# Feed-forward products of a two-block model: weight tiles become the stationary operand, 128 tokens move past them, and the row norm's root lies along the free dimension

## The chip, the cores and the metric

One core of one Trainium2 chip runs the whole program. The metric is the device time of that core in microseconds (us). Engines are named as in the profile: PE is the matmul engine (TensorE), PEld its weight load, DVE the vector engine, ACT the scalar engine, POOL GpSimd, SP the engine that issues most of the DMAs. Everything is float32.

## The reference, cut to what matters

Two transformer-like blocks follow each other on 256 tokens of width 1024. The first has four half feed-forward layers (f0 to f3), two mixers and two gated inputs; the second has attention and a mixture of experts and is not touched. The changed part is this, four times, with D = 1024 and D_FF = 2816:

```python
def rmsnorm(x, g):
    y = x * lax.rsqrt(jnp.mean(x * x, axis=-1, keepdims=True) + EPS)
    return y * g

def swiglu(h, w1, w3, w2):
    return (jax.nn.silu(h @ w1) * (h @ w3)) @ w2

def half_ffn(x, g, w1, w3, w2):
    return x + 0.5 * swiglu(rmsnorm(x, g), w1, w3, w2)
```

## The kernel before

The state x lies in SBUF transposed: `XC` has features on the 128 partitions (8 tiles) and tokens along the free dimension; `H` is the same layout, times the norm's gain. The norm's root is applied late, after the first product, because the root of a token is a common factor of its row.

**Products.** Both products of a layer are done by Strassen's scheme in its Winograd form: tokens in two halves (t = 0, 1), contraction and columns in halves as well, so that one 2x2x2 block product takes seven products instead of eight. The quadrants of a result are called "11", "12", "21", "22" (token half, column half).

**Going up** (`up`, line 884): the 1408 columns of a half are done in `PAIRS` of 512, 512 and 384 columns, first for w1, then for w3, so six groups g = 0 to 5. In a group seven products (called xa, y, xb, z7, xc, xd, z4) have four matmuls each; a matmul has 128 tokens of `H`, or of a sum of token blocks `XS`, as its stationary operand (128x128) and 512 or 384 weight columns moving. Its result has tokens on the partitions and hidden features along the free dimension. The float32 matmul is two MATMUL and two LDWEIGHTS records in the trace. The order of PE in group g is p1 (xa of g), p3 (xd of g-1), p2 (y), p4 (z4 of g-1), p6 (xb), p7 (z7), p5 (xc).

**DVE and ACT beside it.** For each group DVE makes four differences of weight quarters, t1 to t4 (into `TA`, `TB` and in place in the ring), which xc, xb, z7 and z4 wait for (`p5`, `p6`, `p7`, `p4`). ACT copies xa, xb and xc out of PSUM (`copied`, line 3405), DVE adds y, z7 and z4 to the copies (`add`, line 2308). An even group is w1's: ACT makes silu of the result times the token's root, which is a scalar of each partition, `RC` (`silu`, line 3413). An odd group is w3's: DVE multiplies result, root and silu in one instruction (`hidden`, line 2315).

**Turns.** The product with w2 needs the hidden features on the partitions. So after each odd group PE turns the four quadrants by transposes against the identity (`turn_quadrant`, line 938: four transposes of 128x128 for 512 columns, three for 384; `turn` is line 685), and ACT copies them into `HT` (`turned`).

**Going down** (`down`, line 1005): six steps j of two 128-row tiles (the last has one), seven products n = 1 to 7 each with one matmul for each tile: stationary 128x128 of `HT` or of a sum of quarters, moving 512 columns of w2. DVE makes sums and differences in the same way (d1 to d4, `hidden_quarters`). At the end DVE adds the products up to the four quadrants of the output (`c_out`), PE turns each (`turn_output`, four transposes each) and DVE adds the half of it to `XC` (`add_x`).

**The root.** `column_sum` (line 951) sums the squares with ones as the moving operand, one column for each token half; ACT makes a logarithm and an exponential of these two columns (`column_root`).

**What sets the order.** Every engine goes through its own list in order; semaphores tie them. Weights come through a ring of 12 slots of 1 MB, filled in order by SP (`load`, line 4038). A used slot is given back by the next matmul or transpose that has no other signal to give: `mm` and `turn` take the last entry of the list `held` (lines 680 and 689), one slot for each instruction. The last entries of a feed-forward layer are four slots, which the transposes of the output quadrants "22" and "12" give back. After f0, f1 and f2 PE goes on with matmuls of 32 stationary columns for `ada_w` (the modulation), after f3 with the gate's product.

The same seven products stand in the mixers and in the attention of the second block (`seven`, line 762, `product`): for the parts whose result is wanted transposed, the weights are stationary (128x128) and 128 tokens move. In both forms the products, the additions and their order are as in the feed-forward layers.

Of the kernel before, what the change touches and what calls it, by code (L numbers as in the profile page):

```python
# [9 lines left out]
ALU = mybir.AluOpType  # L10
# [3 lines left out]
P = 128  # L14
# [166 lines left out]
def two_blocks(nc, T, out):  # L181

    with ExitStack() as ctx:
# [121 lines left out]
        RC = area(19072, 2)  # L305
# [366 lines left out]
        def _(pe):  # L672
# [202 lines left out]
            def feed_forward(f):  # L875
# [62 lines left out]
                def turn_quadrant(q, g, b):  # L938

                    if q == "12":  # L940
                        emptied(pe, f"{pre}xd{g}")
                    else:
                        pe.wait_ge(sig("hid"), 3 * (3 * f + g // 2) + ("11", "22", "21").index(q) + 1)
                    fill(f"{pre}t{q}{g}", b)
                    count = PAIRS[g // 2][1] // P
                    for j in range(count):
                        turn(bank[b][:, j * P:(j + 1) * P], SG[:, QUAD[q], j * P:(j + 1) * P],
                             full[b] if j == count - 1 else None)

                def column_sum():  # L950
# [19 lines left out]
                for g in range(6):  # L970
# [6 lines left out]
                    if g > 0 and g % 2 == 0:  # L977
                        turn_quadrant("22", g - 1, TT[1])
# [3278 lines left out]
```

## Time and profile before

| | |
|---|---|
| median of 3 runs | 2676.83 us (2676.19 to 2676.96) |
| the profiled execution, its own time | 2673.82 us |
| its span in the trace | 2672.0 us |
| granted clock of PE, mean | 0.963 |
| PE busy | 92% of the span |
| DVE busy | 40% |
| ACT busy | 17% |
| the four feed-forward layers | about 12 to 222, 350 to 557, 595 to 802 and 970 to 1179 us of the span |

The span is the time between the first and the last thing that the trace has; the execution's own time has 1.8 us more, and the median of the runs is 3.0 us above that. Busy shares are means over stages with different limits, so the sections below look at stretches.

### The profile page before, as it was taken

The numbers are of one execution on the slowest core, as the hardware profiler recorded it, in microseconds if no ns is written. First come the engines' busy times: TensorE is split into PE (matmuls) and PEld (weight loads), VectorE is DVE, ScalarE is ACT, GpSimd is POOL, SyncE is SP. The second block draws the span as 40 slices with busy tenths as digits, with TensorE's granted clock in tenths as the row PEclk, the third lists the DMA queues.
The fourth block names the chain that finished last, engine by engine and source line by source line (L and its number), as shares of the span: only waits on it lengthen the run. The fifth ranks groups of instructions, "written<-read, shape, count | busy, mean of one in ns | idle before, by whom it ended". The sixth has DMA issues, their size and how long they took to land.

```text
span 2672.0 us, 27990 instructions
## 1 busy us (share of the span) xinstructions
PE 2455.9 (92%) x11251; PEld 1391.7 (52%) x11251; DVE 1066.1 (40%) x1763; ACT 463.3 (17%) x909; POOL 55.2 (2%) x73
## 2 busy tenths in 40 slices
PE   9999999999999999999999999989889998565657
PEld 5446754464548864559876643333335764221213
DVE  6455554555566654556335632111113252010102
ACT  1101411011113312112223420000002231000001
POOL 0000000000000000012001000000000000000000
PEclk9999999999999999999999999999999999777878
DMA  8457754563459554567422269999998339999998
GB/s 287 143 219 264 275 218 144 218 235 127 172 206 307 197 205 157 205 186 175 150 81 91 91 256 413 428 428 429 428 427 279 110 111 350 429 428 428 428 428 341
DMA packets 215709, 701.07 MB, mean 262 GB/s; under 512 B 14425, under 2 KB 124217, under 8 KB 189945
## 3 DMA queue, kind: packets, MB, share of 16 engines
q1 hardware_dynamic: 208160, 686.72, 67.5%
q10 hardware_dynamic: 5088, 8.33, 1.0%
q0 software_dynamic: 2352, 4.51, 0.8%
q8 instruction: 77, 1.26, 0.2%
q14 instruction: 32, 0.25, 0.0%
HBM read 695.35 MB, written 4.06 MB: 262 GB/s over the span
## 4 chain that ended last, share of the span: by engine, by line
PE 78%; DMA 17%; DVE 3%; issue 1%; ACT 0%; SPq 0%; ACTq 0%; DVEq 0%; POOL 0%
PE bank L678 76%; DMA ring<-moe_w 16%; PE bank L687 2%; DVE AR L2087 1%; DMA ring<-ada_w 1%; DMA ring<-m_w_in 0%; ACT AR L3310 0%; SPq L4048 0%; DVE AR L2090 0%; DMA AR<-vec 0%; DVE AR L2785 0%; DVE AR L3067 0%; DVE H L2090 0%; DVE AR L3182 0%; DVE AR L3066 0%
## 5 line engine op out<-in xcount | busy, mean ns | idle before, releaser
L678 PE MATMUL bank<-ring,AR 128*32 128x512 f32 (+4 forms) x3720 | 920.7, 669 | 168.6 <-DMA ring<-moe_w 161.3
L678 PEld LDWEIGHTS bank<-ring,AR 128*32 128x32 f32 (+2 forms) x3720 | 339.7, 152 | 702.6 <-issue 633.8
L3310 ACT ACTIVATE AR<-bank 128x512 f32<-128x512 f32 (+4 forms) x347 | 184.2, 539 | 1622.2 <-PE bank L678 1078.5
L678 PE MATMUL bank<-AR 128*128 128x512 f32 (+15 forms) x1476 | 397.2, 445 | 18.9 <-DVE AR L3162 7.2
L678 PE MATMUL bank<-H,ring 128*128 128x256 f32 (+3 forms) x2096 | 407.5, 358 | 1.8 <-DVE H L2090 0.8
L678 PE MATMUL bank<-ring,H 128*32 128x512 f32 (+3 forms) x1376 | 373.2, 514 | 2.8 <-DMA ring<-ada_w 1.8
L678 PEld LDWEIGHTS bank<-H,ring 128*128 128x128 f32 (+1 forms) x2096 | 342.3, 188 | 60.6 <-issue 21.7
L2087 DVE TENSOR_TENSOR AR<-AR,bank 128x512 f32<-128x512 f32 (+2 forms) x204 | 124.4, 620 | 578.8 <-PE bank L678 578.0
L678 PEld LDWEIGHTS bank<-AR 128*128 128x128 f32 (+7 forms) x1476 | 206.1, 185 | 160.2 <-issue 128.4
L678 PEld LDWEIGHTS bank<-ring,H 128*128 128x128 f32 (+1 forms) x1376 | 197.6, 168 | 151.4 <-issue 117.7
L2087 DVE TENSOR_TENSOR SX<-ring 128x1024 f32<-128x1024 f32 (+3 forms) x64 | 97.6, 1525 | 290.1 <-PE bank L678 263.4
L678 PE MATMUL bank<-SX,AR 128*128 128x512 f32 (+5 forms) x424 | 150.7, 513 | 2.5 <-ACT SX L3310 2.2
L3310 ACT ACTIVATE AR<-AR 128x512 f32<-128x512 f32 (+7 forms) x174 | 101.4, 613 | 228.7 <-DVE AR L2087 157.2
L2087 DVE TENSOR_TENSOR H<-H,bank 128x512 f32<-128x512 f32 x56 | 38.6, 689 | 209.0 <-PE bank L678 209.0
L687 PEld LDWEIGHTS bank<-cst,AR 128*128 128x128 f32 (+2 forms) x629 | 72.3, 141 | 83.4 <-issue 53.2
L687 PE MATMUL bank<-cst,AR 128*128 128x128 f32 (+2 forms) x629 | 99.3, 280 | 10.4 <-DVE AR L2087 7.2
L678 PEld LDWEIGHTS bank<-SX,AR 128*128 128x128 f32 (+2 forms) x424 | 70.5, 179 | 62.2 <-issue 48.6
L2087 DVE TENSOR_TENSOR ring<-ring 128x1024 f32<-128x1024 f32 (+3 forms) x64 | 97.3, 1520 | 13.1 <-DMA ring<-m_w_in 12.6
L2087 DVE TENSOR_TENSOR AR<-AR 128x256 f32<-128x256 f32 (+8 forms) x186 | 93.5, 531 | 20.2 <-ACT AR L3310 18.0
L2087 DVE TENSOR_TENSOR ring<-ring,AR 128x1024 f32<-128x1024 f32 (+3 forms) x48 | 77.4, 1619 | 5.0 <-PE bank L678 5.0
L2087 DVE TENSOR_TENSOR AR<-ring,SX 128x1024 f32<-128x1024 f32 (+3 forms) x48 | 77.7, 1619 | 0.1
L3310 ACT ACTIVATE AR<-bank,AR 128x512 f32<-128x512 f32 (+3 forms) x96 | 51.6, 557 | 99.2 <-PE bank L678 52.3
(154 smaller groups left out, 1135.0 us busy)
## 6 DMA issues: line engine op xcount, KB each, us to landing
ring<-moe_w SPq DMA_DIRECT2D x164, 2048.0 KB, 18.0
ring<-ffn_w SPq DMA_DIRECT2D x104, 1024.0 KB, 9.6
ring<-ada_w SPq DMA_DIRECT2D x48, 1024.0 KB, 7.4
ring<-moe_w SPq DMA_DIRECT2D x36, 1024.0 KB, 6.1
ring<-m_w_in SPq DMA_DIRECT2D x26, 1024.0 KB, 11.9
ring<-ffn_w SPq DMA_DIRECT2D x32, 768.0 KB, 7.6
ring<-even_w_in SPq DMA_DIRECT2D x24, 1024.0 KB, 7.6
AR<-moe_w SPq DMA_DIRECT2D x18, 512.0 KB, 7.2
```

Source lines behind the costliest of these rows:

```text
L678: ins = pe.matmul(o, lhsT, rhs, start=start, stop=stop, skip_group_check=True)
L687: ins = pe.transpose(o, src, ident[0:n, 0:n])
L2087: return dve.tensor_tensor(o, a, b, op)
L3310: return act.activation(o, i, func, **kw)
```

## The change

All products of the feed-forward layers take the weights as the stationary operand (128x128) and 128 tokens as the moving one. A matmul of 512 columns becomes four, one of 384 becomes three. Results of the way up then have hidden features on the partitions and tokens along the free dimension, 128 tokens for each tile of 128 features, which is the layout that the way down reads. `turn_quadrant` and `turn_output` go, with ACT's `turned`. The output quadrants are added to `XC` straight from `SG`. The root is now a row that is the same on all partitions (`ROW_ROOT`), made from a sum with ones as the stationary operand; it can't be a scalar of the partition any more, so the multiplications with it are DVE instructions of their own: `scaled` (before the silu, in even groups) and `rooted` (the silu times the root, for the odd groups), and `hidden` becomes a plain product that writes into `HT`.

```diff
@@ up @@
-                    for k in range(4):
-                        if name == "xa" and g == 0:
-                            pe.wait_ge(h_ready, first + k + 1)
-                        mm(bank[b][:, 0:n], left(k), right[:, k * n:(k + 1) * n], start and k == 0, k == 3,
-                           full[b] if k == 3 else None)
+                    for j in range(n // P):
+                        for k in range(4):
+                            if name == "xa" and g == 0 and j == 0:
+                                pe.wait_ge(h_ready, first + k + 1)
+                            mm(bank[b][:, j * P:(j + 1) * P], right[:, k * n + j * P:k * n + (j + 1) * P], left(k),
+                               start and k == 0 and j == 0, k == 3, full[b] if k == 3 and j == n // P - 1 else None)
@@ column_sum becomes row_sum @@
-                    for t in range(2):
-                        for k in range(2):
-                            mm(bank[b][:, t:t + 1], squared(name)[0][:, k, t * P:(t + 1) * P], ones[:, 0:1],
-                               t == 0 and k == 0, k == 1, full[b] if t == 1 and k == 1 else None)
+                    for k in range(2):
+                        mm(bank[b][:, 0:S], ones, squared(name)[0][:, k, :], k == 0, k == 1, full[b] if k == 1 else None)
@@ PE, every group; the same calls go behind group 5 @@
-                    if g > 0 and g % 2 == 0:
-                        turn_quadrant("22", g - 1, TT[1])
...
-                    if g > 0 and g % 2 == 0:
-                        turn_quadrant("12", g - 1, TT[0])
...
-                    if g > 0 and g % 2 == 0:
-                        turn_quadrant("21", g - 1, TT[1])
-                    if g % 2:
-                        turn_quadrant("11", g, TT[0])
@@ down @@
-                        if n in (1, 2) and j % 2 == 0:
-                            emptied(pe, f"{pre}t{'11' if n == 1 else '12'}{j + 1}")
+                        if n == 1 and j % 2 == 0:
+                            pe.wait_ge(sig("hid"), hid_count(f, "h", "11", j // 2))
+                        if n == 2 and j % 2 == 0:
+                            emptied(pe, f"{pre}xd{j + 1}")
...
-                            mm(bank[b][:, :], left, right, j == 0 and k == 0, j == 5 and end, signal)
+                            for m in range(4):
+                                mm(bank[b][:, m * P:(m + 1) * P], right[:, m * P:(m + 1) * P], left,
+                                   j == 0 and k == 0 and m == 0, j == 5 and end, signal if m == 3 else None)
@@ end of the layer on PE @@
-                turn_output("11", TT[0])
                 down(4, (4, 5))
                 down(5, (4, 5))
-                turn_output("21", place[1])
                 down(3, (4, 5))
                 for j in (4, 5):
                     held.extend(s for s, _ in loaded[f, "down", j])
-                turn_output("22", 1)
-                turn_output("12", 2)
-
+                pe.wait_ge(sig("c_out"), 4 * f + 4)
@@ DVE @@
+                def scaled(q, g):
...
+                    name, part = LAST[q]
                     emptied(dve, f"{pre}{name}{g}")
...
+                    o = features_by_tile(PART[:, part, 0:n])
+                    tt(o, o, row_root(t, n), ALU.mult).then_inc(sig("hid"), 1)
...
+                def rooted(q, g):
...
+                    dve.wait_ge(sig("silu"), silu_count(f, q, g // 2))
+                    o = features_by_tile(SG[:, QUAD[q], 0:n])
+                    steps[0] += 1
+                    tt(o, o, row_root(t, n), ALU.mult).then_inc(dve_step, 1)
+                    rooted_at[q] = steps[0]
...
                 for g in range(6):
                     if g:
+                        if g % 2 == 0:
+                            rooted("22", g - 1)
+                            rooted("12", g - 1)
                         t1(g)
                         second(g - 1)
                         t3(g)
                         t2(g)
-                        if g % 2 == 0:
-                            hidden("12", g - 1)
+                        (scaled if g % 2 else hidden)("12", g - 1)
+                        rooted(*(("11", g) if g % 2 else ("21", g - 1)))
                     add("y", 0, "xa", g)
                     if g % 2:
-                        if g == 1:
-                            rstd(f"ffn{f}")
                         hidden("11", g)
+                    elif g:
+                        scaled("11", g)
                     t4(g)
+                    if g == 0:
+                        rstd(f"ffn{f}")
+                        scaled("11", 0)
@@ add_x @@
-                    b = filled(dve, f"{pre}x{q}")
+                    dve.wait_ge(sig("c_out"), 4 * f + ("11", "21", "22", "12").index(q) + 1)
...
-                    stt(xs, halves(b, P), 0.5, xs, ALU.mult, ALU.add).then_inc(x_ready, 1)
+                    stt(xs, features_by_tile(SG[:, QUAD[q], :]), 0.5, xs, ALU.mult, ALU.add).then_inc(x_ready, 1)
```

`features_by_tile` views 512 columns as four tiles of 128; `row_root(t, n)` is the 128 roots of a token half, repeated over the tiles. On ACT the silu has no scale any more, `turned` goes, and `root_of_rows` takes a logarithm and an exponential of 256 columns instead of two.

## Rows read from the trace of the kernel before

**Rows 1.** The page: engines' busy shares, and the chain that ended last.

```profile
PE 2455.9 (92%) x11251; PEld 1391.7 (52%) x11251; DVE 1066.1 (40%) x1763; ACT 463.3 (17%) x909; POOL 55.2 (2%) x73
...
PE 78%; DMA 17%; DVE 3%; issue 1%; ACT 0%; SPq 0%; ACTq 0%; DVEq 0%; POOL 0%
```

**Rows 2.** Busy us (records) by stretch, PE's granted clock, DMA share: f0, f1.

```profile
12.00:220.00 208.00, 204.87 (x556) 99.25 (x557) 116.31 (x131) 30.23 (x55) 4.62 (x8) 1.00 0.56 201
343.00:553.00 210.00, 210.00 (x580) 104.48 (x579) 114.00 (x127) 30.33 (x51) 0.00 (x0) 1.00 0.49 178
```

**Rows 3.** The chain in order of time: start, length, what; f1.

```profile
461.31 18.06 PE bank L678 x56
...
497.02 49.78 PE bank L678 x116
```

**Rows 4.** The timeline of PE in the first mixer of layer 1: start, length, what.

```profile
861.79 3.73 PE L678 MATMUL bank<-H,ring 128*128 128x128 f32 x32
...
899.31 3.74 PE L678 MATMUL bank<-H,ring 128*128 128x128 f32 x32
```

**Rows 5.** The timeline of PE in f1, around two groups of turns.

```profile
388.95 0.60 PE L687 MATMUL bank<-cst,AR 128*128 128x128 f32 x4
389.39 3.60 PE L678 MATMUL bank<-SX,AR 128*128 128x512 f32 x8
...
479.21 0.49 PE L687 MATMUL bank<-cst,AR 128*128 128x128 f32 x3
479.54 2.75 PE L678 MATMUL bank<-SX,AR 128*128 128x384 f32 x8
```

**Rows 6.** The timeline at the end of f0, all engines.

```profile
221.28 0.60 PE L687 MATMUL bank<-cst,AR 128*128 128x128 f32 x4
221.48 0.69 DVE L2087 TENSOR_TENSOR AR<-AR,bank 128x512 f32<-128x512 f32 x1 [1.00 <-PE bank L678]
...
222.22 0.66 PE L687 MATMUL bank<-cst,AR 128*128 128x128 f32 x4 [0.34 <-DVE AR L2087]
222.58 22.85 SPq L4038 DMA_DIRECT2D ring<-m_w_in  x10
222.81 3.64 PE L678 MATMUL bank<-ring,H 128*32 128x512 f32 x32
```

**Rows 7.** The chain in order of time, after f0.

```profile
228.60 10.80 DMA ring<-m_w_in
```

**Rows 8.** The timeline at the ends of f1, f2 and f3.

```profile
556.77 3.64 PE L678 MATMUL bank<-ring,H 128*32 128x512 f32 x32
...
804.34 1.42 DVE L2087 TENSOR_TENSOR AR<-AR 128x512 f32<-128x512 f32 x2 [0.62 <-ACT AR L3310]
805.89 1.13 PE L678 MATMUL bank<-AR,cst 128*128 128x256 f32 x4
...
1183.15 4.15 PE L678 MATMUL bank<-H,ring 128*128 128x256 f32 x18 [0.84 <-DVE H L2090]
```

**Rows 9.** The timeline of f0, start of its first group.

```profile
22.22 3.67 PE L678 MATMUL bank<-AR 128*128 128x512 f32 x8 [3.13 <-issue]
```

**Rows 10.** The timeline of f1 in group g = 3: DVE's work behind xc.

```profile
418.48 2.29 DVE L2087 TENSOR_TENSOR SX<-ring 128x2048 f32<-128x2048 f32 x1 [9.73 <-PE bank L678]
420.69 0.68 DVE L2087 TENSOR_TENSOR AR<-AR,bank 128x512 f32<-128x512 f32 x1
...
423.49 2.29 DVE L2087 TENSOR_TENSOR AR<-ring,SX 128x2048 f32<-128x2048 f32 x1
...
431.91 3.60 PE L678 MATMUL bank<-AR 128*128 128x512 f32 x8
```

**Rows 11.** The timeline of f1: the column sum.

```profile
367.46 0.95 PE L678 MATMUL bank<-cst,AR 128*128 128x1 f32 x8
```

**Rows 12.** Groups of instructions by shape, whole kernel: count, busy us, mean ns.

```profile
L678 PEld LDWEIGHTS bank<-H,ring 128*128 128x128 f32 x2032 | 340.4, 191 | 56.7 <-issue 18.6 <-DVE H L2090 1.2 <-DVE H L2812 1.0
...
L678 PE MATMUL bank<-H,ring 128*128 128x128 f32 x576 | 68.3, 275 | 0.0
```

More of the change, by code:

```diff
@@ L304, in two_blocks, with features_by_tile, row_root, hid_count @@
         TA, TB = SX[:, :], area(14336, SLOT)
-        RC = area(19072, 2)
+        ROW_ROOT = area(11264, S)
+        def features_by_tile(v):
+            return v.rearrange("p (j n) -> p j n", n=P)
+        def row_root(t, n):
+            return ROW_ROOT[:, t * P:(t + 1) * P].unsqueeze(1).to_broadcast([P, n // P, P])
+        HID_ORDER = ("s11.0", "s22.0", "h11.0", "s21.0", "h22.0", "s11.1", "h21.0", "s22.1", "h11.1", "s21.1", "h22.1",
+                     "s11.2", "h21.1", "s22.2", "h11.2", "s21.2", "h22.2", "h21.2")
+        def hid_count(f, kind, q, pair):
+            return 18 * f + HID_ORDER.index(f"{kind}{q}.{pair}") + 1
+        def silu_count(f, q, pair):
+            return 12 * f + 4 * pair + ("11", "22", "12", "21").index(q) + 1
         def hidden_sums(j):
@@ L936, in p4, with row_sum @@
                     held.extend(s for s, _ in loaded[f, "up", g])
[L938 to L950, printed above, removed]
+                def row_sum():
                     name, b = f"ffn{f}", TT[0]
@@ L1057, in feed_forward @@
                         down(n, (j,))
-                def turn_output(q, b):
-                    pe.wait_ge(sig("c_out"), 4 * f + ("11", "21", "22", "12").index(q) + 1)
-                    fill(f"{pre}x{q}", b, counted=False)
-                    for k in range(4):
-                        turn(bank[b][:, k * P:(k + 1) * P], SG[:, QUAD[q], k * P:(k + 1) * P], full[b] if k == 3 else None)
                 down(1, (4, 5))
@@ L2322, in hidden @@
                         return
-                    name, part, at = {"11": ("y", 0, 1), "22": ("z7", 2, 2), "21": ("z4", 1, 3)}[q]
+                    name, part = LAST[q]
                     emptied(dve, f"{pre}{name}{g}")
-                    dve.wait_ge(sig("silu"), 3 * (3 * f + g // 2) + at)
-                    stt(SG[:, QUAD[q], 0:n], PART[:, part, 0:n], RC[:, t:t + 1], SG[:, QUAD[q], 0:n],
-                        ALU.mult, ALU.mult).then_inc(sig("hid"), 1)
+                    o = features_by_tile(PART[:, part, 0:n])
@@ new lines, in hidden @@
+                def hidden(q, g):
+                    at, n = PAIRS[g // 2]
+                    o = HT[:, QUAD[q], at:at + n]
+                    dve.wait_ge(dve_step, rooted_at[q])
+                    if q == "12":
+                        b = filled(dve, f"{pre}xd{g}")
+                        tt(o, bank[b][:, 0:n], SG[:, 2, 0:n], ALU.mult).then_inc(free[b], 1)
+                        return
+                    name, part = LAST[q]
+                    emptied(dve, f"{pre}{name}{g}")
+                    tt(o, PART[:, part, 0:n], SG[:, QUAD[q], 0:n], ALU.mult).then_inc(sig("hid"), 1)
@@ L2346, in second @@
                     add("z7", 2, "xc", g)
-                    if g % 2:
-                        hidden("22", g)
+                    (hidden if g % 2 else scaled)("22", g)
                 def third(g):
                     add("z4", 1, "xb", g)
-                    if g % 2:
-                        hidden("21", g)
+                    (hidden if g % 2 else scaled)("21", g)
                 for g in range(6):
                     if g:
+                        if g % 2 == 0:
+                            rooted("22", g - 1)
+                            rooted("12", g - 1)
                         t1(g)
@@ L2442, in decay_sum @@
                     tt(o, o, DECAY2[h], ALU.add).then_inc(sig("dt_made"), 1)
+                rooted("22", 5)
+                rooted("12", 5)
                 d1(0)
@@ L2448, in feed_forward @@
                 hidden("12", 5)
+                rooted("21", 5)
                 hidden_quarters(0)
@@ L3407, in copied @@
                     if g > 0:
-                        act.wait_ge(sig("silu") if g % 2 else sig("hid"), 3 * (3 * k + (g - 1) // 2) + (1, 3, 2)[part])
+                        q, pair = ("11", "21", "22")[part], (g - 1) // 2
+                        if g % 2:
+                            act.wait_ge(sig("silu"), silu_count(k, q, pair))
+                        else:
+                            act.wait_ge(sig("hid"), hid_count(k, "h", q, pair))
                     n = PAIRS[g // 2][1]
@@ L3444, in feed_forward @@
                         silu("21", g - 1)
-                    elif g:
-                        turned("22", g - 1)
+                    copied("xb", 1, g)
+                    if g and g % 2 == 0:
                         silu("11", g)
-                    copied("xb", 1, g)
-                    if g % 2:
-                        turned("11", g)
-                    elif g:
-                        turned("12", g - 1)
-                        turned("21", g - 1)
                     copied("xc", 2, g)
                     if g == 0:
-                        column_root()
+                        root_of_rows()
                         silu("11", 0)
@@ L3465, in feed_forward @@
                             square_tiles("even_c", n, 1)
-                turned("22", 5)
-                turned("12", 5)
-                turned("21", 5)
                 logs()
```

39 lines of the change are left out of this document (15 added, 24 removed).

## The prediction, made before the change was run

> **What bounds the kernel now.** I read four views in this order. First the page: PE is busy 92% of the span and the chain that ended last lies on PE for 78% of it, on DMA for 17%, on DVE for 3% [rows 1]. That is a mean over unlike stages, so next the stretches: in f1 PE is busy for all of 210 us, DVE for 114, ACT for 30, the DMA engines for 49%, and the granted clock is 1.00, which is 2.4 GHz [rows 2]; f0 differs by 3.1 us of idle PE at its start [rows 2, 9]. So a feed-forward layer costs what PE's instructions cost, one behind the other, and the question is what the new form of the same products costs per column. The third view gives today's price, the fourth the new form's, since the mixers already use it.
>
> Today's price: 116 MATMUL records of 512 columns take 49.78 us, 429.2 ns each; 56 records of 384 take 18.06 us, 322.5 ns each [rows 3]. That is 0.838 and 0.840 ns a column.
>
> The new form's price: in the mixer of layer 1 three whole projections lie between the two rows, each 112 records of 128 columns with a weight tile stationary, and they start 37.52 us apart: 37.52 / 336 = 111.7 ns a record, or 0.872 ns a column [rows 4]. A projection has weights from the ring and from `SX`, and moving operands from `H` and from `AR`, as the feed-forward layers will. I take this pitch for all of them.
>
> **Products.** A layer has 6 groups of 7 x 4 matmuls (112 of 512 columns, 56 of 384) and 77 matmuls of 512 on the way down, two records each. Before: 378 x 0.4292 + 112 x 0.3225 = 198.4 us. After: (112 x 4 + 56 x 3 + 77 x 4) x 2 = 1848 records x 0.1117 = 206.4 us. That is +8.0 us a layer, +32.0 us in all. In f0 the first two products (16 records) lie ahead of an idle of 3.1 us that DVE's differences end [rows 9]; their +0.3 us is absorbed there. So +31.7.
>
> **Turns.** Start to start, a group of four turns keeps PE 0.44 us (389.39 - 388.95), one of three 0.33 [rows 5]. A layer has 8 of the first kind and 4 of the second between its products: 4.8 us. They are on the path, for PE has no idle time there [rows 2]. The turns of the output quadrants "11" and "21" stand between products too: 0.9 us. In all -4 x 5.7 = -22.7 us.
>
> **The end of a layer.** "22" is turned while PE would wait for quadrant "12" anyhow (221.28 to 222.22); then "12" takes until 222.81 [rows 6]. Without them PE is ready at 222.2, 0.59 us earlier, and what is late next decides. After f1 it is PE, whose `ada_w` matmuls follow at once [rows 8]: -0.6. After f2 the same matmuls end just as DVE's sum of squares is done (804.34 + 1.42 against 805.89), and after f3 the gate's product waits 0.84 us for DVE's `H` [rows 8]; DVE's chain from quadrant "12" gains only what `add_x` waited for the turn, some 0.15 us by the turn that ended after 222.81: -0.15 each. After f0 it is a DMA. The four slots of the last two steps are given back by instructions of PE, the oldest slot last, and SP waits for that one: today by the first turn of "12", and SP issues 0.36 us behind its start [rows 6]. In the changed kernel no turn is left, so the first four `ada_w` matmuls give them back, each 3.64 / 16 = 0.23 us: 222.22 + 0.91 + 0.25 = 223.4 instead of 222.6. PE then waits 10.8 us for just these loads [rows 7], so f0's end is +0.8, not -0.6. Sum of the four: 0.8 - 0.6 - 0.15 - 0.15 = -0.1.
>
> **The root.** Eight records of one column (0.95 us long) become four of 256, for which the nearest row, the mixer's sum of squares, has 1.13 [rows 8, 11]: +0.2 a layer, +0.8. The longer logarithm and DVE's wait for the root at the end of the first group are covered, see below.
>
> **DVE and ACT: taken at nothing.** DVE gets twelve `scaled` and twelve `rooted` a layer, each like an addition of 512 columns (0.68 us) [rows 10]: 24 x 0.68 = 16 us on top of 114 in 210 us [rows 2], with the scalar operand's part of `hidden` falling away. The cover is the time between xc of a group and xb of the next: t1 starts at 418.48, t2 ends at 425.8, and xb, which waits for t2, starts at 431.91 [rows 10]: 6.1 us to spare. The change puts at most one `scaled` more ahead of t2 (second quadrant), leaving over 5 us; `rooted` and the other `scaled` stand behind t2 or in DVE's idle time before xc (9.7 us). In the first group DVE now waits for the root before t1: the sum (1.1) and the two ACT steps on 256 columns, some 1 us, plus `scaled` 0.7, so about 3 us of these 6. On the way down `rooted` "21" adds 0.7 to a chain that has as much to spare. ACT loses twelve copies. SP and POOL issue nothing new; more PE time only gives weights longer to arrive. If all of DVE's new work were exposed it would cost 16 us a layer; I take zero, since the nearest row has idle DVE on both sides of it.
>
> **Sum.** 31.7 - 22.7 - 0.1 + 0.8 = **+9.7 us**. Against the profiled execution's own 2673.8 us that is 2683.5; against the median of the runs, which lies 3.0 above it, 2686.5. A measurement of this kernel can tell about 0.2% (5.4 us) from no change; this is 0.36%.
>
> **A rule against the change.** In the trace a load of a 128x128 float32 tile lasts 191 ns, longer than the 111.7 ns from one record to the next, so loads overlap with each other or with products [rows 4, 12]. The Trainium skill ("TensorE: Matmul & The Clock Gate", "Back-to-back issue gap") says that sustained spacing is set by the load and the product together, 81 ns at 128 columns and 131 ns at 512; per column that is 2.5 times as much for the short ones. By that ratio 198 us of products would become some 490. The trace of the mixers speaks against it at this type: 4% a column, not 150%.
>
> **The rivals.**
> (a) Streaming alone sets the pace in these longer runs, with the loads wholly hidden, so that 128 columns cost a quarter of 512: 107.3 ns a record. Then the products cost nothing extra, and the change is 9.7 - 32.0 = -22.3 us: 2654.5, faster. It decides below a pitch of 110.4 ns, where the 9.7 us are used up (9.7 / 7392 records = 1.3 ns). For it: turns and saved copies are real. Against it: the pitch is the same in each of the mixer's three projections to 0.1 ns. 7%.
> (b) The DMA waits of the mixer after f0 absorb what f0 grew by (about 2 us): +7 us, 2684. Against it: those loads are issued only when the layer's last slots are given back [rows 6, 7], so they move along with it. 5%, over half of it within 0.2%.
> (c) DVE comes late once a group, because a `scaled` or `rooted` waits for ACT's silu and holds t1 behind it: five groups x 0.7 x 4 layers = +14, 2700, slower still. For it: DVE is strictly in order, and `rooted` stands right ahead of t1. Against it: that silu is made a group earlier, and 6 us are spare. 10%.
> (d) The weight load sets the pace, one 191 ns load behind another: 1848 x 0.191 = 353 us a layer, +620 in all, about 3290. [...] The changed kernel would do in the feed-forward layers what the mixers don't do in [rows 4]. 2%.
> That the change doesn't do what it says is no case here: every product and turn is written out.
>
> **How the numbers follow.** The forecast has 76%. Its own spread comes from the pitch (0.3 ns either way is 2.2 us), the ends of the layers (all four at -0.6 would be 2.3 us less, all four at +0.8 would be 3.3 us more) and the root (0 to 0.8): 2682 to 2691, and of its 76% I put 7% at a sum under 5.4 us, where it can't be told from no change. The range takes in (b) and the milder half of (c): 2680 to 2694. Outside are (a), (d), the worse half of (c) and sizes missed: two in ten. Faster 7% from (a); same 10% from the forecast's low edge and (b); slower 83% from the rest.
>
> **What would show it.** Right: in the changed profile the feed-forward records are 128 columns at a pitch near 111.7 ns, a group of 512 columns (56 records before, 224 after) lasts 25.0 us instead of 24.0 plus turns, PE stays at 100% in f1 with DVE near 130 us of it, the layers are 2.3 us longer each, and the `m_w_in` wait after f0 starts later relative to the last product. Wrong: a pitch other than that of the mixers; idle time of PE inside a layer released by DVE (t2, t3 or a hidden quarter); a different order of lateness at the ends. The whole forecast fails if the pitch in the layers is under 110.4 ns or the turns held more time than their rows show.

## The result and the profile after

| | before | after |
|---|---|---|
| median of 7 runs each | 2676.83 us | 2688.49 us (2682.47 to 2691.38) |
| ratio | | 1.0041, 95% interval 1.0031 to 1.0051 |
| the profiled execution, its own time | 2673.82 us | 2689.21 us |
| its span | 2672.0 us | 2686.7 us |
| PE, PEld, DVE, ACT busy | 92, 52, 40, 17% | 92, 68, 42, 16% |

One of the seven executions of the kernel before took 5110.45 us; the ratio leaves it out and the median hardly feels it. The change costs 11.7 us by the medians, 0.41% by the ratio. The forecast was +9.7 and 2686.5 us, with 2680 to 2694 as the range: the sign and the size came out. The sum, however, is made of other parts than the forecast's, and the experiments are mostly about that.

The page of the changed kernel, against [rows 1]: five thousand more records on PE, 430 us more of weight loads, 53 us more on DVE, 28 less on ACT.

```profile
PE 2458.6 (92%) x16427; PEld 1819.8 (68%) x16427; DVE 1119.3 (42%) x1859; ACT 435.0 (16%) x861; POOL 53.6 (2%) x73
...
PE 78%; DMA 17%; DVE 3%; issue 1%; ACT 1%; SPq 0%; ACTq 0%; DVEq 0%; POOL 0%
```

Busy us (records) by stretch, the granted clock, DMA share and GB/s, as in [rows 2]: f0, f1, and a stretch of 3 us near the start of f0.

```profile
12.00:224.00 212.00, 208.89 (x1851) 208.34 (x1852) 129.43 (x154) 23.03 (x42) 4.60 (x8) 0.99 0.55 198
347.00:560.00 213.00, 213.00 (x1868) 211.80 (x1867) 127.79 (x150) 23.24 (x39) 0.00 (x0) 1.00 0.50 177
22.30:25.30 3.00, 3.00 (x15) 3.00 (x16) 3.00 (x3) 0.00 (x0) 0.00 (x0) 0.52 1.06 265
```

In f1 PE is still never idle, now with its weight load busy for 211.8 of 213 us beside it, and DVE has 127.8 us where about 130 were foretold. The third line was foretold by nothing: there PE ran at 0.52 of its clock, which is the lower level, 1.2 GHz.

The timeline of PE in f1, from xb of group g = 1 to xb of g = 2, and the sum of squares as a row ([rows 5, 11] before):

```profile
373.41 1.03 PE L699 MATMUL bank<-AR,cst 128*128 128x256 f32 x4
...
388.57 3.74 PE L699 MATMUL bank<-AR 128*128 128x128 f32 x32
...
413.58 3.74 PE L699 MATMUL bank<-AR 128*128 128x128 f32 x32
```

Seven products, 224 records, take 413.58 - 388.57 = 25.01 us: 111.7 ns a record, the mixers' pitch [rows 4], with nothing between the products.

The timeline of DVE in the next group, g = 3, which is the one of [rows 10], and of PE. The piece of 0.69 us at 427.88 is new: the `scaled` that the change puts ahead of t2.

```profile
424.95 2.29 DVE L2077 TENSOR_TENSOR SX<-ring 128x2048 f32<-128x2048 f32 x1 [9.62 <-PE bank L699]
427.17 0.68 DVE L2077 TENSOR_TENSOR AR<-AR,bank 128x512 f32<-128x512 f32 x1
427.88 0.69 DVE L2077 TENSOR_TENSOR AR<-AR 128x512 f32<-128x512 f32 x1
...
430.69 2.28 DVE L2077 TENSOR_TENSOR AR<-ring,SX 128x2048 f32<-128x2048 f32 x1
...
438.60 3.74 PE L699 MATMUL bank<-AR 128*128 128x128 f32 x32
```

t2 ends at 433.0 and xb, which waits for it, starts at 438.60: 5.6 us to spare, where the forecast had "over 5". DVE's new work in f1 is covered.

**Where the time went.** I laid marks of PE in both traces side by side: the start of a layer's first product, the end of its last, the start of the next stage. Up to the first product behind f3 (1183.15 before, [rows 8]; 1195.88 after) the changed kernel is 12.73 us behind:

| stretch | after less before, us | the forecast's term |
|---|---|---|
| the four layers, first product to last product's end, without the clock | 2.43 + 2.47 + 2.26 + 2.58 = +9.74 | +9.8 |
| the clock's fall in f0 (32 records in 5.02 us, not 3.57) | +1.45 | none |
| last product to next stage: f0, f1, f2, f3 | -0.59 -0.59 -0.59 +0.02 = -1.75 | -0.1 with the next line |
| the two mixers that follow f0 and f2 | +1.90 + 1.50 = +3.40 | |
| before f0 | -0.13 | none |

The rest of the program, which the change doesn't touch, adds 1.9 us in these two executions (the spans are 14.64 us apart, 12.73 of them at the mark), and I have no cause for the sum. It isn't a steady shift. At about 1500 us the changed kernel makes up 1.28 us: there the clock of the kernel before was at 0.50 (the stretch below), while at the same instructions, 1511 to 1514 us, the changed kernel's was 1.00. A second profile of the kernel before (experiment 9) gets up to 2.9 us ahead of its first over the same part and ends 0.2 us ahead. So 1.9 us is of the size by which two executions of one kernel differ along the way. By the medians the whole is 11.7.

```profile
1499.00:1502.00 3.00, 3.00 (x16) 1.72 (x16) 1.70 (x5) 2.60 (x6) 0.00 (x0) 0.50 0.01 3
```

The timeline at the end of f0 (all engines; [rows 6] before), and the two waits of the mixers that grew, the second of them new:

```profile
222.35 2.84 PE L699 MATMUL bank<-AR,ring 128*128 128x128 f32 x24
...
225.23 0.69 DVE L2077 TENSOR_TENSOR AR<-AR,bank 128x512 f32<-128x512 f32 x1 [0.67 <-PE bank L699]
...
225.97 3.64 PE L699 MATMUL bank<-ring,H 128*32 128x512 f32 x32 [0.78 <-DVE AR L2077]
...
227.17 25.33 SPq L4045 DMA_DIRECT2D ring<-m_w_in  x11
...
243.72 1.22 DVE L2077 TENSOR_TENSOR ring<-ring 128x1024 f32<-128x1024 f32 x1 [7.93 <-DMA ring<-m_w_in]
...
250.95 3.69 PE L699 MATMUL bank<-ring,H 128*128 128x256 f32 x16 [1.09 <-DVE AR L2089]
...
324.05 3.64 PE L699 MATMUL bank<-ring,H 128*32 128x512 f32 x32 [2.71 <-DMA ring<-ada_w]
...
838.48 2.02 PE L699 MATMUL bank<-AR,SX 128*128 128x128 f32 x16 [1.39 <-ACT AR L3331]
```

The last product ends at 225.0; with no turn to make, PE waits 0.78 us for DVE and goes on, 0.59 us sooner behind the product than before. But the slots now come back by the `ada_w` matmuls, and SP issues `m_w_in` at 227.17, 2.1 us behind the last product instead of 1.3 (222.58 - 221.28). Through DVE's differences of `m_w_in` this reaches PE. The same waits in the trace of before:

```profile
239.53 1.22 DVE L2087 TENSOR_TENSOR ring<-ring 128x1024 f32<-128x1024 f32 x1 [7.17 <-DMA ring<-m_w_in]
...
246.76 3.69 PE L678 MATMUL bank<-ring,H 128*128 128x256 f32 x16 [0.33 <-DVE AR L2099]
...
318.99 3.64 PE L678 MATMUL bank<-ring,H 128*32 128x512 f32 x32 [1.85 <-DMA ring<-ada_w]
```

So PE idled 0.33 and 1.85 us there, and idles 1.09 and 2.71 now, which with 0.20 for a sum of squares is nearly all of the first mixer's +1.90; the new 1.39 is most of the second's +1.50. It never "waits 10.8 us for these loads": the row of the chain [rows 7] is the way of the last-ending dependence, and while that way lay on the DMA, PE had `ada_w` products to do.

### The profile page after: what moved, and what is told of

Its sections match the earlier page's. It is cut to its first block, busy times and chain, and to the rows that moved or that the text cites. A ratio compares the mean times of both kernels' runs of the same rounds, so it can differ in the third digit from the quotient of the medians.

```text
span 2686.7 us, 38311 instructions
## 1 busy us (share of the span) xinstructions
PE 2458.6 (92%) x16427; PEld 1819.8 (68%) x16427; DVE 1119.3 (42%) x1859; ACT 435.0 (16%) x861; POOL 53.6 (2%) x73
## 4 chain that ended last, share of the span: by engine, by line
PE 78%; DMA 17%; DVE 3%; issue 1%; ACT 1%; SPq 0%; ACTq 0%; DVEq 0%; POOL 0%
PE bank L699 76%; DMA ring<-moe_w 15%; PE bank L708 1%; DVE AR L2077 1%; DMA ring<-m_w_in 1%; DMA ring<-ada_w 1%; ACT AR L3331 0%; DVE AR L2080 0%; SPq L4055 0%; DMA AR<-vec 0%; SPq L4045 0%; DVE AR L2806 0%; DVE XC L2083 0%; DVE SX L2077 0%; DVE H L2080 0%
## 5 line engine op out<-in xcount | busy, mean ns | idle before, releaser
L699 PE MATMUL bank<-ring,AR 128*32 128x512 f32 (+2 forms) x2896 | 563.7, 691 | 173.8 <-DMA ring<-moe_w 166.5
L699 PE MATMUL bank<-H,ring 128*128 128x128 f32 (+2 forms) x4208 | 651.8, 316 | 3.3 <-DVE H L2080 1.5
L699 PEld LDWEIGHTS bank<-H,ring 128*128 128x128 f32 (+1 forms) x4208 | 582.5, 190 | 63.1 <-issue 22.5
L699 PE MATMUL bank<-AR,ring 128*128 128x128 f32 (+2 forms) x3664 | 434.0, 278 | 0.0
L699 PEld LDWEIGHTS bank<-AR,ring 128*128 128x128 f32 (+2 forms) x3664 | 419.4, 191 | 4.5 <-issue 1.0
L699 PE MATMUL bank<-AR 128*128 128x128 f32 (+14 forms) x2252 | 401.9, 349 | 19.1 <-DVE AR L3183 7.2
L699 PEld LDWEIGHTS bank<-AR 128*128 128x128 f32 (+6 forms) x2252 | 275.8, 188 | 100.1 <-issue 75.6
L2077 DVE TENSOR_TENSOR AR<-AR 128x512 f32<-128x512 f32 (+8 forms) x306 | 168.6, 575 | 58.9 <-ACT AR L3331 51.8
L699 PE MATMUL bank<-AR,SX 128*128 128x128 f32 x1440 | 172.0, 275 | 1.4 <-ACT AR L3331 1.4
L699 PEld LDWEIGHTS bank<-AR,SX 128*128 128x128 f32 x1440 | 166.3, 192 | 1.6 <-issue 1.6
L2077 DVE TENSOR_TENSOR ring<-ring 128x1024 f32<-128x1024 f32 (+3 forms) x64 | 97.3, 1520 | 15.2 <-DMA ring<-m_w_in 14.7
```

What stands on the lines that cost most here:

```text
L699: ins = pe.matmul(o, lhsT, rhs, start=start, stop=stop, skip_group_check=True)
L2077: return dve.tensor_tensor(o, a, b, op)
```

## The experiments

The theory: the changed kernel is slower by more records at the mixers' pitch (+32) less the turns (-23), and by small waits at the layers' ends. The rivals: not the records' length costs, but something else that the new form brings (which operand is loaded, DVE's new work, the late slots). Ratios are to the kernel before, run on the same chip. Differences to the changed kernel are to its 2688.49 us, which was measured apart from them; its seven executions spread from 2682.47 to 2691.38 us, so a few us between such medians are not clear of noise, and the ratios with their intervals decide.

**1. Short records alone.** The kernel before, tokens still stationary, each product cut into pieces of 128 columns; turns and all else as before.

```diff
-                        mm(bank[b][:, 0:n], left(k), right[:, k * n:(k + 1) * n], ...)
+                        for j in range(n // P):
+                            mm(bank[b][:, j * P:(j + 1) * P], left(k), right[:, k * n + j * P:k * n + (j + 1) * P], ...)
```

> The kernel before, with its 128 tokens still stationary, but every product's 512 or 384 moving columns cut into pieces of 128, each with its own weight load. Turns, the column root and the work of DVE and ACT stay as they are. Theory (the short record is what costs): the pitch is the 111.7 ns of the mixers although the roles of the operands are not swapped, 1848 records a layer, +8.0 us a layer, some +32 us against the kernel before (2709). Rival (the cost comes with the swapped roles or with DVE's new work, not with the length of the records): under +8 us, and a pitch of 107.3 ns.

Measured: 2708.24 against 2676.27 us, +32.0, ratio 1.0115 (1.0099 to 1.0132). The timeline of PE in f1, around a group of turns:

```profile
398.81 3.74 PE L678 MATMUL bank<-ring,AR 128*128 128x128 f32 x32
402.38 0.60 PE L687 MATMUL bank<-cst,AR 128*128 128x128 f32 x4
402.82 3.74 PE L678 MATMUL bank<-SX,AR 128*128 128x128 f32 x32
406.39 3.74 PE L678 MATMUL bank<-ring,H 128*128 128x128 f32 x32
```

406.39 - 402.82 = 3.57 us for 32 records, 111.7 ns, now with the token tile stationary. The price is the record's length and has nothing to do with which operand stands still. The layer f2 with its end takes 830.17 - 615.71 = 214.46 us where it took 802.32 - 595.84 = 206.48: +7.98, the forecast's +8.0.

**2. Records of 256 columns.** As 1, in pieces of 256 (384 is 256 + 128).

```diff
+                        for at in range(0, n, 256):
+                            to = min(at + 256, n)
+                            mm(bank[b][:, at:to], left(k), right[:, k * n + at:k * n + to], ...)
```

> The kernel before with its products cut into pieces of 256 columns (384 into 256 and 128), each with its own weight load, turns and all else as before. Theory (a record takes its columns' time unless its 128x128 weight load is longer, 111.7 ns): the mixers' 215.9 ns for 256 columns, +1.6 us a layer, +6 us against the kernel before. Rival (every further record costs the same 5.9 ns, whatever its length): +2.9 us a layer, +11.5.

Measured: 2685.01 us against 2676.26, +8.8, ratio 1.0031 (1.0019 to 1.0043). That lies between the +6 and the +11.5 of the two expectations, so the pitch has to decide. The timeline of PE in f1, products of 512 and of 384 columns:

```profile
387.52 3.62 PE L678 MATMUL bank<-AR 128*128 128x256 f32 x16
390.97 3.62 PE L678 MATMUL bank<-ring,AR 128*128 128x256 f32 x16
...
469.73 2.79 PE L678 MATMUL bank<-ring,H 128*128 128x256 f32 x16
472.35 2.79 PE L678 MATMUL bank<-ring,AR 128*128 128x256 f32 x16
...
322.57 5.31 PE L678 MATMUL bank<-ring,H 128*32 128x512 f32 x32 [2.45 <-DMA ring<-ada_w]
```

16 records of 256 columns take 3.45 us; by the starts of 31 in a row they are 215.8 ns apart. Eight times 384 take 2.62 us, 327.5 ns each, which is 215.8 + 111.7. So 512 columns cost 429.2 ns in one record, 431.6 in two, 446.8 in four. The price is not the same for each cut: the first halving adds 2.4 ns, the second 15.2. By those pitches a layer grows by 378 x 2.4 + 112 x 5.0 ns = 1.5 us, 5.9 in all, and f1 has grown by just that (355.55 to 563.52, where it was 350.29 to 556.77). The mark behind f3 has 9.7 (1192.86): the rest are two falls of the clock, 1.5 us like that of experiment 9, and 1.9 in the first mixer, where 32 records are busy for 5.31 us instead of 3.64 (last line; the granted clock was 0.50 from 323 to 325). How often they come in unprofiled executions no run shows: the medians' 8.8 is 2.9 above the layers' 5.9, and how much of that is the clock is open.

**3. The turns put back.** The changed kernel with transposes of the identity, which nobody reads, at the places where the turns stood, those of the output included.

```diff
+                    if g > 0 and g % 2 == 0:
+                        idle_turns(count, TT[1])
```

> The changed kernel with transposes of the identity put back on PE where the turns stood (60 a layer, nobody waits for them, ACT copies nothing). Theory: they cost what the rows of the kernel before show, 5.7 us a layer between the products and at most 0.6 at its end, so +23 us (22 to 25) on the changed kernel, about +34 on the kernel before. The first of the two at a layer's end also gives the slots back early, which may take 1 to 2 us off. Rival (turns were partly free, or cost more than their rows): under +18 or over +28.

Measured: 2707.70 us, +19.2 on the changed kernel's 2688.49, ratio to before 1.0113 (1.0096 to 1.013). That is less than the 22 to 25 expected. The timeline of PE:

```profile
400.22 0.60 PE L708 MATMUL bank<-cst 128*128 128x128 f32 x4
400.66 3.74 PE L699 MATMUL bank<-AR,SX 128*128 128x128 f32 x32
...
1216.96 60.19 PE bank L699 x414
```

A group of four holds PE for 0.44 us (400.66 - 400.22), as [rows 5] has it. The last line is of the chain: it starts at the mark behind f3. A layer up to the next stage is 6.27 us longer (f2: 613.55 to 827.98, where the changed kernel has 602.79 to 810.95), which is the forecast's 5.7 and the 0.59 of its end: the turns were worth what their rows said. Three such layers and 5.7 for f3 make 24.5, but at the mark in the last line the kernel is only 1216.96 - 1195.88 = 21.1 us behind the changed one. The 3.4 us between are in the mixers, which are 4.0 us shorter (0.6 us at the start and in f0 go the other way): the turns at a layer's end give the slots back again, and PE's waits of 1.09 and 1.39 us are gone.

**4. DVE's new work taken away.** The changed kernel with the multiplications by the root cut to 8 columns; they leave out the norm's root for all other columns. The routing of the second block then sees other numbers, so this one is read by its marks in the first block.

```diff
-                    o = features_by_tile(PART[:, part, 0:n])
-                    tt(o, o, row_root(t, n), ALU.mult).then_inc(sig("hid"), 1)
+                    o = PART[:, part, 0:8]
+                    tt(o, o, ROW_ROOT[:, 0:8], ALU.mult).then_inc(sig("hid"), 1)
```

> The changed kernel with the multiplication by the root cut to 8 columns wherever it is an instruction of its own from SBUF (nine of the twelve scaled ones, all twelve rooted ones a layer); semaphores and order stay. The other columns go on without the root. DVE loses some 13 us of work a layer. Theory (DVE is covered): no change of PE's times within a layer, 0 us (-1 to +1) against the changed kernel. Rival (DVE's new work is exposed once a group): -3 to -14 us.

Measured: 2686.65 us, ratio 1.0037 (1.0024 to 1.0049), the changed kernel's own being 1.0041. Busy us in f1:

```profile
347.00:560.00 213.00, 213.00 (x1867) 211.86 (x1866) 118.03 (x150) 23.32 (x39) 0.00 (x0) 1.00 0.49 177
```

DVE has 9.8 us less work and PE is as busy as it was; f1 up to the next stage takes 208.27 us (355.62 to 563.89) where the changed kernel takes 208.36. The medians are 1.8 us apart, which the ratios can't tell. So rival (c) falls here, and with it the expectation's rival that DVE's new work is exposed once a group.

**5. Only the way up changed.** The changed kernel, with the way down as before: tokens stationary, 512 columns moving, and the output's turns.

```diff
-                            for m in range(4):
-                                mm(bank[b][:, m * P:(m + 1) * P], right[:, m * P:(m + 1) * P], left, ...)
+                            mm(bank[b][:, :], left, right, j == 0 and k == 0, j == 5 and end, signal)
```

> The changed kernel with the products of the way down in their old form (128 tokens of the hidden features stationary, 512 columns moving) and the output quadrants turned again; the way up stays changed. By the rows: products -2.66 us a layer, the turns of 11 and 21 +0.87, the end of the layer -0.25 to +0.6: about -1.5 a layer, -4 to -8 us on the changed kernel. The wait for the projection weights behind the third layer, which PE newly has, should be gone with the turns that give the slots back early. Rival (the way down gains more by its missing turns than its products cost): faster changed kernel, so this one would be slower than it.

Measured: 2678.11 us, 10.4 less than the changed kernel and more than the 4 to 8 expected, ratio 1.0005 (0.9996 to 1.0015): no difference from before that can be told, and clear of the changed kernel's 1.0031 to 1.0051. The timeline at the same place as above (SP) and the chain's mark:

```profile
224.73 25.30 SPq L4053 DMA_DIRECT2D ring<-m_w_in  x11
...
1187.06 60.19 PE bank L699 x414
```

At the mark it is 8.8 us ahead of the changed kernel: 5.2 in the four layers with their ends and 3.6 in the mixers, where PE's waits of 1.09 and 1.39 us are gone. Layer f2 with its end takes 206.48 us before, 206.94 here and 208.16 in the changed kernel, so the way up adds 0.5 and the way down 1.2. The rows say why: on the way down records grow by 77 x 8 x 0.1117 - 77 x 2 x 0.4292 = +2.7 us a layer, against 0.9 for two turns of outputs and 0.59 at the end. The way up has the other 5.3 us of records, and twelve turns of 4.8 us against them. This is what the sum over a whole layer hid: on the way up the turns nearly pay for the change (0.5 us short), on the way down they don't.

**6. Slots given back earlier.** The changed kernel, with the last four ring slots given back by matmuls of the last two steps as soon as each was read for the last time.

```diff
+                held.extend((lo5, lo4))
                 down(4, (4, 5))
                 down(5, (4, 5))
-                down(3, (4, 5))
-                for j in (4, 5):
-                    held.extend(s for s, _ in loaded[f, "down", j])
+                down(3, (4,))
+                held.extend((hi4,))
+                down(3, (5,))
+                held.extend((hi5,))
```

> The changed kernel; only the order in which a feed-forward layer's last four ring slots are given back is other: the two lower ones by the product n = 4, behind n = 7, the upper one of step 4 within the last product. Theory (behind f0 and f2 the mixers wait for weights whose loads start when these slots come back, later than in the kernel before, since no turn is left to give them back): SP issues the first of them some 8 us ahead of the layer's end, the rest before the next stage has begun; the wait of DVE for m_w_in behind f0 shrinks by 3 to 6 us, the one behind f2 goes for PE (1.4 us): -4 to -7 us against the changed kernel, 2681 to 2684. Rival (the DMA engines' rate sets these waits, or the wait for ada_w in mid mixer takes it up): 0 to -2.

Measured: 2684.00 us, 4.5 less than the changed kernel, ratio 1.0032 (1.002 to 1.0044). The interval overlaps the changed kernel's (1.0031 to 1.0051), so by the medians alone the gain is not clear of noise; the traces have to carry it. SP's queue and PE:

```profile
216.28 31.64 SPq L4049 DMA_DIRECT2D ring<-m_w_in  x11
...
319.96 3.64 PE L699 MATMUL bank<-ring,H 128*32 128x512 f32 x32 [1.07 <-DMA ring<-ada_w]
```

`m_w_in` is issued at 216.28, 10.9 us earlier, PE's waits of 1.09 and 1.39 us are gone and that for `ada_w` is 1.07 instead of 2.71. Together 4.1 us, and the mark lies 5.4 earlier (of that 1.3 because the clock did not fall in this execution). The lengths of the two mixers in all traces in which the clock did not fall there, from the stage behind the layer to the first product of the next, us:

| | first mixer | second mixer |
|---|---|---|
| the kernel before, its repeat (9) | 127.48, 127.09 | 168.06, 168.24 |
| slots late: the changed kernel, 4, 8 | 129.38, 129.37, 127.89 | 169.56, 169.50, 168.60 |
| turns at the layer's end again: 3, 5 | 127.05, 127.34 | 167.94, 167.95 |
| changed, slots early: 6, 11 | 126.42, 127.21 | 168.21, 168.21 |
| before, slots early: 7, 10 | 127.14, 127.25 | 168.03, 168.04 |

Each trace with late slots is longer in both than each of the others, so the late slots are a real part of the cost. Its size is not fixed: over the first profile of the kernel before it is 3.4 us in the changed kernel, 3.3 in experiment 4 and 0.95 in experiment 8, whose slots come back as late.

**7. The same in the kernel before.**

```diff
+                held.extend((lo5, lo4))
                 turn_output("11", TT[0])
...
-                for j in (4, 5):
-                    held.extend(s for s, _ in loaded[f, "down", j])
+                held.extend((hi5, hi4))
```

> The kernel before with the last four ring slots of a feed-forward layer given back early as in the run above (the lower two by the turns of quadrant 11 and the products behind them, the upper ones by the turns of quadrant 22). Theory: the wait for m_w_in behind f0 (10.8 us in the chain) shrinks by 3 to 5 us; behind f2 nothing is to gain: -3 to -5 us against the kernel before, 2672 to 2674, faster than both kernels. Rival: 0, taken up by the wait for ada_w later in the mixer. The clock in f0's first wait: 1.00, as in the kernel before, since the records ahead of it are long.

Measured: 2675.97 us against 2676.26, ratio 0.9995 (0.9986 to 1.0004): nothing. A miss. I had read [rows 7] as time that PE loses. PE there idles for 0.33 us, so there was next to nothing to win. In the trace PE's wait for `ada_w` fell too, from 1.85 to 1.20 us, but the first mixer is only 0.34 us shorter and f1 0.35 us longer. The clock, expected at 1.00 in f0's first wait, fell there. That the late slots cost only once they pass the slack that the `ada_w` products give fits both kernels, but no run varied the slack.

**8. PE kept at work before the fall of the clock.** The changed kernel, with ten products that nobody reads in the wait ahead of f0's third product.

```diff
+                    if g == 0 and f == 0:
+                        stay_awake(TT[0], H[:, 0, 0:P], 10)
                     p6(g)
```

> The changed kernel with ten idle products of 128x128 (20 records, 2.2 us, read by nobody) on PE in the 3.0 us in which it waits for DVE's first differences in f0. Theory (PE's granted clock falls to its lower level in that wait and costs 1.45 us, because the 32 records behind it take 5.02 us instead of 3.57): the clock stays at 1.00 and the 32 records take 3.6 us, -1.4 us against the changed kernel. Rival (the clock falls for the short records, not for the idle time): the records take 5 us as before, 0.

Measured: 2683.94 us, 4.6 less than the changed kernel where 1.4 was expected, ratio 1.0032 (1.002 to 1.0044), again with an interval that overlaps the changed kernel's. The timeline of PE in f0, the changed kernel's first and then this one's:

```profile
22.28 5.18 PE L699 MATMUL bank<-AR 128*128 128x128 f32 x32 [2.98 <-issue]
27.30 3.74 PE L699 MATMUL bank<-AR,ring 128*128 128x128 f32 x32
```

```profile
19.30 2.40 PE L699 MATMUL bank<-H 128*128 128x128 f32 x20
22.32 3.81 PE L699 MATMUL bank<-AR 128*128 128x128 f32 x32 [0.63 <-issue]
```

32 records take 3.65 instead of 5.02 us. The mark is 3.8 us earlier, of which this is 1.4; the rest lies in the two mixers (1.5 and 1.0 us; PE's wait for `ada_w` is 1.35 us instead of 2.71, that of 1.39 us in the second is 0.44), though SP issues `m_w_in` as late behind the last product as in the changed kernel; why was not settled.

**9. The kernel before, once more.** Unchanged, one profile: does the clock's fall belong to the change?

> The kernel before, unchanged, for a second profile of it. Theory (the clock's fall in f0 does not hang on the change): it is seen here too with a good chance, and the products behind the wait then take 1.5 to 3 us longer. Rival (the kernel before never has it): clock 1.00 through f0 as in its first profile.

Measured: 2675.08 us. The timeline and the stretch in f0 ([rows 9] is the same place in the first profile, 3.67 us):

```profile
22.30 5.19 PE L678 MATMUL bank<-AR 128*128 128x512 f32 x8 [3.16 <-issue]
```

```profile
22.30:25.30 3.00, 3.00 (x4) 1.45 (x5) 3.00 (x3) 0.00 (x0) 0.00 (x0) 0.50 1.04 279
```

No: the kernel before falls to half the clock after the same wait, in this execution and not in its first one. The term of +1.45 in the table is a difference between two executions; nothing ties it to the change.

**10 and 11. Both remedies together,** early slots and idle products, in the kernel before and in the changed one.

> The kernel before with both repairs: the four slots given back early and the ten idle products in f0's first wait. Theory (the clock falls in that wait in some executions of every kernel, 1.5 to 3 us each time, and the early slots are worth at most the 2.2 us that PE idles in the first mixer): clock 1.00 in f0, f0 as long as in the kernel before's trace, PE's idle in the first mixer under 1.5 us, -1 to -3 us against the kernel before: 2673 to 2675, the fastest of all kernels here. Rival (idle time before the second block is made up by its DMA waits): 0.

> The changed kernel with both repairs. Theory: what is left against the kernel before with both repairs is products less turns and the ends of the layers, 4 x (8.0 - 5.7 - 0.6), some +7 us: 2680 to 2683, -4 to -7 against the changed kernel. Rival (the repairs lose their gain to later DMA waits): 2685 or more.

Measured: the kernel before with both 2674.47 us against 2675.91, ratio 0.9991 (0.9982 to 1.0): 1.4 us, less than can be told. PE's wait for `ada_w` was expected under 1.5 us and is 2.18. The changed kernel with both 2682.84 us, 5.7 less than without (the two remedies alone gave 4.5 and 4.6, so they don't add up), +6.9 on before, ratio 1.0026 (1.0016 to 1.0037). PE's wait for `ada_w`, in the one and in the other:

```profile
318.88 3.64 PE L678 MATMUL bank<-ring,H 128*32 128x512 f32 x32 [2.18 <-DMA ring<-ada_w]
```

```profile
320.70 3.64 PE L699 MATMUL bank<-ring,H 128*32 128x512 f32 x32 [1.87 <-DMA ring<-ada_w]
```

With the late slots and the clock out of the way, what is left is what the layers themselves cost: 9.74 of the table, less 1.75 at their ends, gives 8.0, and 6.9 was measured by the medians (8.1 at the mark, 1191.15 against 1183.02). No version beats the kernel before by more than can be told.

## Why the prediction was right

**The price of a record: right, and tested twice.** 111.7 ns in the layers, in the changed kernel and in experiment 1, whose +32.0 us is the forecast's +32.0. Rival (a), 107.3 ns, and rival (d), 191 ns a load, are both refuted by the rows of f1. PEld is busy for 211.8 of 213 us with loads of 190 ns that start 111.7 ns apart, so loads overlap each other. The rule named in the prediction (the Trainium skill, "TensorE: Matmul & The Clock Gate", "Back-to-back issue gap"), by which short records would cost 2.5 times as much a column, does not hold for these float32 records: it is 4%.

**The turns: right.** A layer with turns put back is longer by 6.27 us, the 5.7 foretold and the 0.59 of its end. The layers as a whole, +9.74 for +9.8, confirm both terms in their difference, and experiment 5 shows how they lie in f2: +0.5 us on the way up, +1.2 on the way down.

**DVE and ACT at nothing: right.** 5.6 us to spare were measured where "over 5" was foretold; experiment 4 takes the work away and nothing moves. Rival (c) falls.

**The end of a layer: the mis-sized term.** "Sum of the four: 0.8 - 0.6 - 0.15 - 0.15 = -0.1." Measured, ends and the mixers behind them together: f0 +1.31, f1 -0.59, f2 +0.91, f3 +0.02, in all +1.65. f1 is as foretold. For f0 the mechanism was right, SP's issue comes 0.8 us later behind the last product, but it costs more than it moves: PE's waits grew by 0.76, 0.86 and 0.20 us, against the 0.59 that the end gained. For f2 I read only the next instruction (DVE's sum of squares) and not the loads behind it, although the same four slots come back late there: `m_w_in` is issued at 812.15, and PE waits 1.39 us at 838.48 where it waited for nothing. With the slots back early (experiment 6) the two mixers are 4.3 us shorter, and with the turns at the layer's end again (3 and 5) 4.0 and 3.6. In experiment 8 the same late slots cost only 0.95 us, by which the four ends would sum to -0.8: the forecast's -0.1 lies between two executions, and its closeness to one of them would be luck.

**A right term for a wrong reason.** "PE then waits 10.8 us for just these loads." It did not: 0.33 us of idle PE was all until the wait for `ada_w` 70 us later, and experiment 7, built on that reading, gained nothing. The row is one of the chain, which says where the last-ending way lay, not that an engine stood still. The forecast survived it because it charged only the shift of the issue.

**The base.** The forecast put 3.0 us between the profiled execution and the median. The changed kernel's median lies 0.7 us below its profiled execution instead: from profile to profile the forecast of 2683.5 us is 5.7 short of 2689.21, from median to median 2.0. That the median came out so close is in part luck. The clock's fall after PE's 3 us wait in f0 (1.4 us, experiments 8 and 9) is part of why executions of one kernel differ, and of why the profiles' difference at the mark (+12.7) is more than the layers and mixers make.

A slip in rival (d): its 353 us a layer come to 2676.8 + 620 - 22.7 = 3274 us, not 3290; no chance hung on it.

Rival (b) went the other way: the mixer's DMA waits did not absorb what f0 grew by, they added to it.

## What to carry to other kernels

Price a change of operand roles by the record: count records before and after, take both pitches from rows of the same type, and set the removed transposes against them stage by stage, since here one half of the change nearly paid for itself and the other did not. When instructions are removed at the end of a stage, ask what else they did: here they gave buffers back, and the waits came 25 us later and more, in two stages, one of which I had not looked at. A long DMA entry in the chain is no wait; only the idle time printed beside an instruction of the bound engine is, and it is the most that an earlier load can win back there.

## What the runs showed of the hardware that was not expected

- A float32 matmul of 128x128 stationary costs 111.7, 215.8, 322.5 and 429.2 ns a record for 128, 256, 384 and 512 columns. From 256 on a column adds 0.834 ns ((429.2 - 215.8) / 256), and 384 lie on that line; 128 columns would cost 109.1 ns by it and take 2.6 more. Where below 256 this begins was not tried.
- After the wait of 3 us in f0 PE's clock was granted at half (1.2 GHz) in some executions of either kernel and not in others: in the traces of the changed kernel, of experiments 1 to 5, 7 and 9 it fell, in the first of before and in 6 it did not. The waits of 2.13 and 2.45 us in the first mixer of experiments 1 and 2 were followed by the same, those of 2.71 us in the changed kernel and of 2.27 us in experiment 5 were not. In 7 the fall in f0 lasted twice as long, as the timeline of PE shows:

```profile
22.25 6.59 PE L678 MATMUL bank<-AR 128*128 128x512 f32 x8 [3.13 <-issue]
```

- In none of the three traces with idle products in that wait did it fall (8, 10 and 11); without them it stayed up in two of ten. The eight records behind the wait in experiment 10 take 3.67 us:

```profile
22.34 3.67 PE L678 MATMUL bank<-AR 128*128 128x512 f32 x8 [0.94 <-issue]
```
